# Inner sums of a compression as one product on all 128 rows, with a zero-padded moving side

## What was changed

The windows of keys and values share one buffer of 32 positions x 60 columns on all 128 rows. Keys write rows 0 to 63, columns 0 to 29; values write rows 64 to 127, columns 30 to 59; the other two quarters are zero. For each position one product of 128 rows (keys' weights above values' weights) and 60 columns gives keys' sums in columns 0 to 29 and values' sums in columns 30 to 59 of one bank. GpSimd sets the whole buffer to zero in each of the two layers, after the last residual additions of the layer before, and VectorE waits for that before it writes windows. The windows and `cmp_w1` trade places within the same space.

```diff
-            lay.cmp_w1 = merge[:, 4:20, :].rearrange("p a n -> p (a n)").rearrange("p (l f) -> p l f", f=P)
+            lay.cmp_w1 = merge[:, 0:16, :].rearrange("p a n -> p (a n)").rearrange("p (l f) -> p l f", f=P)
...
-            lay.wins = [merge[half[kv], 0:4, 0:240].rearrange("p a (l n) -> p a l n", n=30) for kv in range(2)]
+            lay.wins = merge[:, 16:24, :].rearrange("p a n -> p (a n)")[:, 0:32 * 60].rearrange("p (l n) -> p l n", n=60)
...
             def hidden(lay):
 
-                banks = [work.take(pe, lay.name, "hidden", kv) for kv in range(2)]
+                bank = work.take(pe, lay.name, "hidden")
                 pe.wait_ge(dve_ready, lay.name, "windows", 1)
                 pe.wait_ge(cmp_w1_in, lay.name, 1)
                 for l in range(32):
-                    for kv in range(2):
-                        i = mm(banks[kv][:, 0:30], lay.cmp_w1[lay.half[kv], l, :], lay.wins[kv][:, l // 8, l % 8, :],
-                               l == 0, l == 31)
-                        if l == 31:
-                            i.then_inc(*hidden_summed.mark(lay.name, kv))
+                    i = mm(bank[:, 0:60], lay.cmp_w1[:, l, :], lay.wins[:, l, :], l == 0, l == 31)
+                i.then_inc(*hidden_summed.mark(lay.name))
...
                     dve.wait_ge(copied_dve, x.key)
+                    dve.wait_ge(pool_ready, name, "zeros")
                     for l8 in range(4):
                         src = lay.cmp_in[kv][g][:, 16 * (l8 // 2):16 * (l8 // 2) + 240].rearrange("p (n l) -> p l n", l=16)
-                        i = do.tensor_tensor(lay.wins[kv][:, l8, :, 15 * g:15 * g + 15],
+                        at = 30 * kv + 15 * g
+                        i = do.tensor_tensor(lay.wins[half, 8 * l8:8 * l8 + 8, at:at + 15],
                                              src[:, 8 * (l8 % 2):8 * (l8 % 2) + 8, :],
                                              pe[:, 8 * l8:8 * l8 + 8].unsqueeze(2).broadcast_to([64, 8, 15]), ALU.add)
...
-                    dve.wait_ge(hidden_summed, name, kv)
-                    do.tensor_copy(x, work.of(name, "hidden", kv)[:, 0:30]).then_inc(*done(0))
-                    work.empty((name, "hidden", kv), dve_step, name, "cubic", kv, 0)
+                    dve.wait_ge(hidden_summed, name)
+                    do.tensor_copy(x, work.of(name, "hidden")[:, 30 * kv:30 * kv + 30]).then_inc(*done(0))
+                    if kv:
+                        work.empty((name, "hidden"), dve_step, name, "cubic", kv, 0)
...
             def second_layer(lay):
                 for g in lay.lead:
                     turn(g)
+                    if g is lay.b_k[0]:
+                        pool.wait_ge(added, A1.out[7].key if lay is S0 else S0.ples[7].key)
+                        do.memset(lay.wins, 0.0).then_inc(*pool_ready.mark(lay.name, "zeros"))
```

## The computation

```python
def compress(kv, pe, w1, w2):                 # kv: (1, 256, 2 groups, 64)
    nc = (S - CMP_LEN) // CMP_STRIDE + 1      # 15, with CMP_LEN 32 and CMP_STRIDE 16
    idx = np.arange(nc)[:, None] * CMP_STRIDE + np.arange(CMP_LEN)[None, :]
    blocks = kv[:, idx] + pe[None, None, :, None, :]
    hid = jax.nn.gelu(jnp.einsum('bnlgd,ldf->bngf', blocks, w1))   # w1: (32, 64, 128)
    return jnp.einsum('bngf,fd->bngd', hid, w2)
```

## Where the time went without the edit

| | |
|---|---|
| median of 3 runs | 1634.73 us (1633.45 to 1634.84) |
| profiled execution | 1640.24 us, span 1637.3 us |
| TensorE products, weight loads | 94%, 88% of the span |
| VectorE, ScalarE, GpSimd | 71%, 53%, 17% of the span |
| chain that ended last | PE 62%, DVE 20%, ACT 7%, DMA 3%; PE line L948 alone 59% |
| L948 MATMUL, rounded kind, 128x272 (+1 forms), x2000 | mean 300 ns |
| L2652 GpSimd product of 128x1024 f32 (+4 forms), x40 | mean 1324 ns |
| mean granted TensorE clock | 0.97 |

### Profiler output for the unedited kernel

The page is one execution under the profiler, slowest core; times in us unless marked ns, Lnnn a source line. Parts: engine busy times, 40 slices in busy tenths (PEclk is TensorE's granted clock), DMA queues, the critical chain, the costliest instruction groups (busy, mean ns, idle before and its releaser), DMA issues.

```text
span 1637.3 us, 29738 instructions
## 1 busy us (share of the span) xinstructions
PE 1545.4 (94%) x12064; PEld 1437.9 (88%) x12064; DVE 1163.3 (71%) x2067; ACT 870.3 (53%) x1737; POOL 277.5 (17%) x267
## 2 busy tenths in 40 slices
PE   7999879999999988999889999999898999999986
PEld 6878879888999988789789889899898989999986
DVE  6795784577667886456956688776875589776874
ACT  4765564455647433456654236666354335666453
POOL 2122120122212113011222110122012111112011
PEclk9998989999999999999999899999999899999998
DMA  8423456443445422054249355434448455443541
GB/s 203 129 78 70 123 152 150 112 105 109 125 157 158 149 82 74 26 129 129 78 111 183 104 130 156 128 117 139 165 155 173 121 129 155 130 129 105 205 136 52
DMA packets 258225, 207.09 MB, mean 126 GB/s; under 512 B 76862, under 2 KB 250769, under 8 KB 257962
## 3 DMA queue, kind: packets, MB, share of 16 engines
q1 hardware_dynamic: 249322, 200.80, 43.9%
q10 hardware_dynamic: 8768, 4.40, 1.7%
HBM read 204.14 MB, written 1.05 MB: 125 GB/s over the span
## 4 chain that ended last, share of the span: by engine, by line
PE 62%; DVE 20%; ACT 7%; DMA 3%; issue 3%; SPq 2%; POOL 1%; ACTq 0%; POOLq 0%; DVEq 0%
PE psum L948 59%; DVE weights_lo L1827 8%; ACT weights_hi L1395 3%; PE psum L1104 3%; DMA weights<-in_b_w_in 2%; SPq L902 2%; DVE arena L1997 1%; DVE neg_max L2163 1%; ACT normed_hi L1496 1%; DVE residual L1964 1%; DVE arena L2002 1%; DMA weights<-in_w_in 1%; ACT squares L1494 1%; DVE arena L1841 1%; DVE squares L2159 1%
## 5 line engine op out<-in xcount | busy, mean ns | idle before, releaser
L948 PE MATMUL psum<-normed_hi,weights_hi 128*128 128x272 f32 (+1 forms) x2000 | 599.8, 300 | 16.1 <-DVE weights_lo L1827 12.5
L948 PE MATMUL psum<-normed_hi,weights_lo 128*128 128x272 f32 (+1 forms) x2000 | 576.7, 288 | 0.0
L948 PE MATMUL psum<-normed_lo,weights_hi 128*128 128x272 f32 (+1 forms) x2000 | 576.6, 288 | 0.0
L1827 DVE TENSOR_TENSOR weights_lo<-weights,weights_hi 128x1024 fp32r<-128x1024 f32 (+1 forms) x374 | 460.2, 1271 | 87.8 <-ACT weights_hi L1395 87.0
L1395 ACT CAST weights_hi<-weights 128x1024 fp32r<-128x1024 f32 (+1 forms) x374 | 373.6, 1039 | 139.6 <-PE psum L948 68.3
L948 PEld LDWEIGHTS psum<-normed_hi,weights_hi 128*128 128x128 f32 x2000 | 385.1, 193 | 32.5 <-issue 25.5
L948 PEld LDWEIGHTS psum<-normed_lo,weights_hi 128*128 128x128 f32 x2000 | 384.8, 192 | 1.7
L948 PEld LDWEIGHTS psum<-normed_hi,weights_lo 128*128 128x128 f32 x2000 | 384.7, 192 | 0.0
L948 PE MATMUL psum<-arena_rounded,weights_hi 128*128 128x256 f32 (+1 forms) x1536 | 292.6, 292 | 14.8 <-DVE arena L1997 8.4
L948 PE MATMUL psum<-arena 128*64 128x128 f32 (+15 forms) x2104 | 252.8, 312 | 13.2 <-DVE arena L2400 11.4
L948 PEld LDWEIGHTS psum<-arena_rounded,weights_hi 128*128 128x128 f32 x1536 | 245.0, 194 | 19.4 <-DVE arena L1997 8.8
(11 more groups left out here) (271 smaller groups left out, 1814.5 us busy)
## 6 DMA issues: line engine op xcount, KB each, us to landing
weights<-in_w_in SPq DMA_DIRECT2D x56, 1024.0 KB, 5.4
weights<-in_b_w_in SPq DMA_DIRECT2D x32, 1024.0 KB, 9.3
weights<-in_c_w_in SPq DMA_DIRECT2D x16, 1024.0 KB, 5.6
weights<-in_a_w_in SPq DMA_DIRECT2D x12, 1024.0 KB, 5.1
weights<-in_w_up SPq DMA_DIRECT2D x12, 1024.0 KB, 5.1
weights<-in_w_in SPq DMA_DIRECT2D x34, 256.0 KB, 4.6
weights<-in_a_w_in SPq DMA_DIRECT2D x32, 256.0 KB, 4.6
weights<-in_a_w_out SPq DMA_DIRECT2D x8, 1024.0 KB, 5.3
```

Of the source, the lines that this page charges most:

```text
L948: return do.matmul(out, lhsT, rhs, start=start, stop=stop, skip_group_check=True)
L1827: do.tensor_tensor(lo(p)[:, c, :], raw(p)[:, c, :], hi(p)[:, c, :].bitcast(F32), ALU.subtract) \
```

## On the chip

New time over old: 0.9947, so faster.

The changed kernel takes 1626.11 us (median of 4 runs, 1625.15 to 1627.46) against 1634.78 us before (4 runs). The ratio is 0.9947, 95% interval 0.9934 to 0.9961: 8.7 us faster, with 6.4 to 10.8 us inside the interval. Forecast were 1621 us and a range of 1613 to 1629.

A forecast was written before the change was run, and what follows sets the result against it. TensorE alone was taken to set the pace in the two stretches. Per layer 6.3 us of products and 1.2 us after them, twice that 15 us, less 1.5 us for weights, gave 1621 us, range 1613 to 1629.

The forecast's parts named there:

- the products become shorter, 3.3 to 4.8 us per layer: Inner sums of both second-block layers: 64 records of 60 columns take 3.3 us if loads hide, 4.8 us if they add.
- the old pace at full clock: Old inner-sum stretch: 41 records go in 2 us, 49 ns each, before the granted clock falls to 0.50.
- no fall of the clock, and 1.2 us per layer behind the stretch: New stretch and projections behind it: no clock fall, or a short one; 1.2 us saved per layer where the clock holds.
- The second reason, a fuller array: New inner-sum stretch: the array is fuller, given as a reason to expect no clock fall or a short one.
- TensorE alone sets the pace there, and what it saves is kept: Inner-sum stretches: TensorE busy throughout, VectorE and ScalarE at 0.00, no DMA; about 6.3 us of products saved per layer.
- the 1.5 us taken off for weights that arrive with less slack: Deduction from the 15 us saved over both layers, because weights arrive with less slack: 1.5 us.
- the zeroing and the wait for it lie off the path: Added GpSimd memset of 1,920 columns: about 2.5 us, some 10 us before its reader, with GpSimd 17% busy.
- The way to a slower kernel, a delay of the windows: Zeroing holds GpSimd's rotary products, delaying windows, and weights miss their pause: about 5 us net lost, 1640 us; slower 0.03.

## Afterwards

### Why the prediction was right in its direction, and too large in its gain

**The main cause is the granted clock.** During the old stretch TensorE's clock fell from 1.00 to 0.50 (2.4 to 1.2 GHz) while the engine was busy all the time, and it came back only behind the stretch. After the change it stays at 1.00. The old stretches of inner sums took 10.60 and 9.76 us, the new ones 7.06 us each; the unchanged projection group behind them went from 4.36 and 5.14 us to 2.90 us each. These add up to 9.9 us, which is what the profile shows from the first stretch to the end of the span (735.8 us before, 725.9 us after). The timed difference is 8.7 us, with 6.4 to 10.8 us inside its interval. The kernel went from 1634.78 to 1626.11 us; 1621 us and a range of 1613 to 1629 had been forecast.

**What shows that it is the clock.** The old 64 half-row products of 30 columns, only handed out in three lots between projection groups, kept the clock at 1.00 and took 726.0 us from the first lot to the end; that kernel's timed ratio was 0.9962 (0.9950 to 0.9974). Half-row products over all 60 columns, as many as before, also kept the clock: 725.1 us, ratio 0.9957 (0.9942 to 0.9972). The new layout with the old products lost the clock again and took the old time, ratio 0.9999 (0.9986 to 1.0011). So neither the joining of keys and values in one product nor the smaller number of products is what made the kernel faster. Each profile holds two such stretches: the clock fell in all eight whose products of 30 columns stood in one lump, and in none of the eight with 60 columns or with three lots. The ratio with three lots is 0.0015 higher than that of the change, about 2.5 us; the intervals overlap, and where such a difference would come from is not settled.

**Step: the products become shorter, 3.3 to 4.8 us per layer.** This is the term that was mis-sized. The prediction took 50 ns per record of 60 columns from products of 256 columns, whose weight loads were thought to hide behind the move, or 75 ns if the load adds to the move. It does not say where 75 comes from; the 49 ns that it gave the old records and 25 ns more for 30 more columns would give it. Measured were 112 ns, 7.06 us per layer. At full clock, by the 49 ns, the old products would have taken 6.3 us, so 1.5 to 3.0 us of the 6.3 us to be saved per layer were to come from shorter products and the rest from the clock. The first part came to nothing. Three runs say what sets this: full-row products take 112 ns with 60 columns and also with 30; half-row products take 111 ns when neighbours lie on the same 64 rows, and 54 ns when they alternate between the two halves. So with so few columns the pace of these f32 products is set by something paid per record, not by the columns moved, and two of them overlap if they lie on different row halves. The old order had this overlap already: 128 records at 54 ns are 6.9 us. One full-row record replaces two overlapped ones and takes the time of both. Against the half-row products over 60 columns the joining saves 0.2 us a layer (7.06 and 7.29 us), against the old ones at full clock, by this estimate, nothing.

The Trainium skill fits this in two places. "TensorE: Matmul & The Clock Gate", section LDWEIGHTS (loading the stationary operand), gives a weight load of P columns as P / 1.2 ns, 107 ns for 128 columns, and says that the number of rows does not matter. The 111 and 112 ns from record to record, for 64 and 128 rows, lie close to it at full clock; at half clock 0.21 us were measured, which the page's figure does not cover. That the load is what sets this pace is an inference; no run changed the columns loaded. "TensorEngine Tiling (Array Packing)", section Key Properties, says that different tiles can load weights and multiply in parallel; the 54 ns of alternating halves against 111 ns on one half agree with it.

**Step: the old pace at full clock.** The prediction divided 2 us by 41 records and had 49 ns. The count of a window includes records that only reach into it from either side, and each lasts about 0.28 us. From start to start the pace is 54 ns. The same error gave 87 ns at half clock, where 106 ns were measured; it makes any pace from such a count too fast.

**Step: no fall of the clock, and 1.2 us per layer behind the stretch.** Right, and sized too low: 1.5 and 2.2 us. Of the two reasons given, the first was that the new stretch would be as short as the time for which the clock had stayed full in the old one. It was not: the old clock was at 0.50 at the latest 4.5 us after the start in the first layer (from 906 us, with the start at 901.53) and 6 us after it in the second (from 1292.3 us, start 1286.31), and the new one stayed at 1.00 through 7.06 us. This reason failed, so that no fall came was partly luck. The second reason, a fuller array, was only half right. Filling all 128 rows does not keep the clock: with full rows and 30 columns (the values' sums left out) it fell to 0.50, and that kernel took 731.0 us from the first stretch to the end. Half rows with 60 columns kept it. In this stretch it was the padding to 60 columns, the part of the change that adds only zeros, that kept the clock up, and it cost no measurable time, since the pace did not depend on the columns.

**Step: TensorE alone sets the pace there, and what it saves is kept.** Right. The pieces above add up to the whole 9.9 us; behind the first stretch TensorE waited 1.0 us in all for `weights_lo` before and 1.2 us after. So of the 1.5 us taken off for weights that arrive with less slack, 0.2 us showed.

**Step: the zeroing and the wait for it lie off the path.** Right: the memset took 1.69 us (estimated 2.5 us), and the new layout with its zeroing, but the old products, gave a ratio of 0.9999 to the kernel before. The way to a slower kernel, a delay of the windows, did not happen.

In sum the prediction expected 7.5 us less per layer from products and clock. The profile shows 3.5 and 2.7 us in the stretch and 1.5 and 2.2 us behind it, about 5 us per layer. The time lay within the range because the clock's part, the larger one, was there; the part for shorter products was not.

### What to carry to other kernels

Before joining or widening small products, read their pace from start to start and the granted clock of their stretch: a stretch of short products in which TensorE is busy 100% of the time can still lose half its clock, and hands part of the loss to the full-size work behind it. Here both padding the moving side and spreading the small products between large ones cured it; padding was free here because 30 and 60 columns had the same pace, and where the pace follows the columns it would have to be weighed anew. Products on the two row halves, in turn, already overlap, so one full-row product in their place saves records and hardly any time.

### What the runs showed of the hardware that was not expected

- f32 products of 30 and of 60 columns take the same 112 ns per record on 128 rows, and the same 54 ns on alternating row halves, at the full clock.
- The order of otherwise equal products mattered more than anything in the change. With all keys ahead of all values, instead of in turn, the first stretch took 24.4 us instead of 10.6 us and the kernel 1661.7 us instead of 1635.3 us.
- The granted clock fell to 0.50 although the profile shows TensorE busy 2.00 of 2.00 us: the busy share alone does not tell whether the clock is kept. What exactly the chip counts was not tested.
